# Attention steps placed behind every second half-item or value slot of the input projection

## The edit

The steps of an even m no longer stand behind their own half or slot; they stand behind the next one, ahead of the steps of the odd m. Nothing else changes: the same instructions, sizes, buffers and semaphores.

```diff
@@ the list of steps, key and query chunks
                         if half:
                             self.steps.append(("item", c, b))
-                        if m >= 0:
-                            self.steps += after[m]
+                        if m >= 0 and m % 2:
+                            self.steps += after[m - 1] + after[m]
                         m += 1
                 continue
             for s in range(VSLOTS):
@@ value chunks
                     if (3 * KC * (tile + 1) - 1) // (2 * KC) == s:
                         self.steps.append(("item", c, tile))
-                self.steps += after[m]
+                if m % 2:
+                    self.steps += after[m - 1] + after[m]
                 m += 1
```

## The program it belongs to

```python
proj = _rmsnorm(x, g) @ w                 # q_sb | k_sb | v_sb | q_dil | k_dil | v_dil
# heads A: stick-breaking attention
z = einsum('bqhd,bkhd->bhqk', q, k) * SCALE + sb_bias
log_1m = where(mask, log_sigmoid(-z), 0)
a = where(mask, exp(log_sigmoid(z) + reverse_cumsum(log_1m) - log_1m), 0)
o_a = a @ v
# heads B: dilated windows (128,1), (512,4), (2048,16), softmax with a position bias
o_b = combine_by_denominators(softmax(q @ k.T * SCALE + bias) @ v)
x = x + concat(_rmsnorm(o_a, g_sb), _rmsnorm(o_b, g_dil)) @ w_out
y = x + square(relu(_rmsnorm(x, g_mlp) @ w_up)) @ w_down    # then a last RMSNorm
```

## The kernel as it stood

| what | us |
|---|---|
| median of 3 runs (lowest to highest) | 506.65 (505.94 to 508.86) |
| the profiled execution | 505.97 |
| its span on the slowest core (core 5) | 504.4 |
| spans of all cores | 493.2 to 504.4 |
| TensorE matmuls busy | 457.3 (91%) |
| VectorE busy | 190.9 (38%) |
| ScalarE busy | 138.7 (27%) |
| GpSimd busy | 106.1 (21%) |

### One profiled run, no edit

The page is one execution under the profiler, slowest core; times in us unless marked ns, Lnnn a source line. Parts: engine busy times, 40 slices in busy tenths (PEclk is TensorE's granted clock), DMA queues, the critical chain, the costliest instruction groups (busy, mean ns, idle before and its releaser), DMA issues. The chain is left out here.

```text
span 504.4 us, 11911 instructions; the slowest of 8 cores (493.2 to 504.4 us)
## 1 busy us (share of the span) xinstructions
PE 457.3 (91%) x4570; PEld 417.8 (83%) x4570; DVE 190.9 (38%) x369; ACT 138.7 (27%) x296; POOL 106.1 (21%) x84
## 2 busy tenths in 40 slices
PE   0878689899999699969999999999799999999995
PEld 0877467888898689958989887888799999999995
DVE  1987793936644805304323140531212222200002
ACT  1745403454313244112414332253140000000001
POOL 1437504141312130071734306000000000000000
PEclk9979888999999889989999999999999999999999
DMA  7876946462676420895845283412999999995001
GB/s 196 262 239 161 266 128 176 114 188 81 226 226 196 136 85 1 134 241 172 268 129 173 84 270 74 136 41 64 330 332 343 340 336 347 346 348 195 1 1 44
DMA packets 28757, 93.73 MB, mean 186 GB/s; under 512 B 6624, under 2 KB 13536, under 8 KB 23792
## 3 DMA queue, kind: packets, MB, share of 16 engines
q1 hardware_dynamic: 22928, 74.91, 48.7%
q0 software_dynamic: 4800, 17.53, 11.7%
q10 hardware_dynamic: 976, 0.54, 0.4%
HBM read 91.39 MB, written 10.16 MB: 201 GB/s over the span
## 5 line engine op out<-in xcount | busy, mean ns | idle before, releaser
L665 PE MATMUL both_acc<-pr_x_parts,pr_w_parts 128*128 128x344 f32 x576 | 105.9, 337 | 7.1 <-POOL pr_w_parts L549 4.7
L665 PEld LDWEIGHTS both_acc<-pr_x_parts,pr_w_parts 128*128 128x128 f32 x576 | 94.6, 196 | 13.5 <-issue 11.7
L687 PE MATMUL both_acc<-pr_w_parts,pr_x_parts 128*128 128x256 f32 x768 | 102.6, 288 | 0.8 <-ACT at_V L1039 0.8
L687 PEld LDWEIGHTS both_acc<-pr_w_parts,pr_x_parts 128*128 128x128 f32 x768 | 94.9, 191 | 6.2 <-issue 5.3
L549 POOL TENSOR_TENSOR pr_w_parts<-ra_w_raw,pr_w_parts 128x1024 fp32r<-128x1024 f32 x15 | 36.2, 2415 | 54.4 <-PE at_misc L701 44.9
L1666 ACT ACTIVATE de_square<-de_x 128x136 f32<-128x136 f32 x8 | 2.1, 308 | 108.9 <-DVE de_x L1678 108.9
L1024 ACT ACTIVATE at_wT<-at_turned 128x512 f32<-128x512 f32 x32 | 19.1, 598 | 44.5 <-PE at_turned L733 44.4
L1640 PE MATMUL de_third<-de_h,de_w 128*128 128x136 f32 x256 | 30.0, 279 | 0.0
L1640 PEld LDWEIGHTS de_third<-de_h,de_w 128*128 128x128 f32 x256 | 29.8, 190 | 0.0
L977 ACT ACTIVATE pr_w_parts<-ra_w_raw 128x1024 fp32r<-128x1024 f32 x16 | 16.9, 1056 | 41.8 <-DMA ra_w_raw<-in_w_in 41.8
L1337 DVE STREAM_TRANSPOSE at_kT<-at_ring 128x1024 f32<-128x1024 f32 x21 | 25.8, 1232 | 3.3 <-DMA at_ring<-in_cache_sb_k,pr_k_rows 2.9
(11 more groups left out here) (188 smaller groups left out, 622.6 us busy)
## 6 DMA issues: line engine op xcount, KB each, us to landing
de_w<-in_w_rest SPq DMA_DIRECT2D x36, 1024.0 KB, 15.0
ra_w_raw<-in_w_in SPq DMA_DIRECT2D x16, 512.0 KB, 6.0
qu_w_query<-in_w_in SPq DMA_DIRECT2D x8, 512.0 KB, 10.3
at_stay<-by_distance SPq DMA_DIRECT2D x8, 512.0 KB
out<-in_win_k SPq DMA_DIRECT2D x8, 510.0 KB
out<-in_win_v SPq DMA_DIRECT2D x8, 510.0 KB
fi_x<-in_xT SPq DMA_DIRECT2D x8, 344.0 KB, 8.8
at_ring<-in_win_k SPq DMA_DIRECT2D x4, 512.0 KB, 5.5
```

Source lines behind the costliest of these rows:

```text
L665: last = pe.matmul(acc[:, i % 2, 0:BANK], w[:, kc, :], x[:, kc, cols], start=(kc == 0 and part == 0), stop=(kc == KC - 1 and part == 2))
L687: last = pe.matmul(acc[:, i % 2, 0:2 * P], x[:, kc, tile * P:(tile + 1) * P], w[:, :, kc, :], start=(kc == 0 and part == 0), stop=(kc == K ...
```

## Forecast, written ahead of the run

TensorE was taken as the bound, its matmuls busy 90% or more of nearly every projection slice. Terms 6.8 + 2.6 + 2.4 + 1 - 0.9 - 2 = +9.9 us, taken as +7: 513.5 us, range 508 to 520.

## Measured

The edit cost 2.9% of the run time.

The changed kernel takes 521.25 us (median of 4 runs, 518.94 to 523.66) against 506.51 us before: 1.0287 times as long, 95% interval 1.0238 to 1.0337, or 14.7 us more. The forecast was 513.5 us, 508 to 520.

What follows compares the result with a forecast made beforehand.

Steps and rivals of the forecast that it cites:

- a step that stands right behind its own producer: On TensorE, steps that now follow their producer at once wait for it: 6.8 us for turns, 2.6 us for sample's weights.
- Where the loss was sought: On TensorE: no work is taken away; each wait added or removed before the last value tile lies on the path.
- the copy of the sample's transposed weights: At sv 0 and sv 2, the product waits for two ScalarE copies of 382 ns and a start: 1.3 us each.
- The second such place: The other of sv 0 and sv 2, now followed at once by the product that reads it: 1.3 us of 2.6.
- key transposes behind scans: Key transposes queued behind scans: a wait estimated at 1 us.
- The neighbouring turns: Nine couples of turns back to back over eight pairs of heads; each second turn waits some 0.75 us, 6.8 us in all.
- The low halves of the value weights: Three value chunks get their last low half from GpSimd late, behind new values: about 0.8 us each, 2.4 us.
- The last turn: The step of m = 94 goes behind the last value tile and gives back 0.9 us.
- Older waits on VectorE: Existing waits of TensorE on VectorE may shrink by 2 us.
- The discount: Where two of the waits overlap one hides the other, so the sum of +9.9 us was taken as +7.

## Afterwards

### Why the prediction was wrong

In the list of steps, m numbers the halves of the key items and the slots of 16 matmuls of the value projection; a step written down for an even m moved back by one of them.

The direction was right (slower, forecast with a chance of 0.82), the size was half of the measured one: +7 us forecast, 513.5 us with a range up to 520, and 521.25 us measured. The main cause of the loss is a short copy on ScalarE that the change put behind an instruction waiting for a load: TensorE waited 7.1 us for it (median of the cores), where the forecast had 1.3 us. A second cause, 5.7 us, was not in the forecast. What it did foresee, a step that stands right behind its own producer, cost 5.2 us for the turns (the transposes of a pair of heads' weights) and 0.7 us for the sample's weights, so that +7 came near half of the loss is in part luck.

**Where the loss was sought.** The forecast said that no work changes, that only waits of TensorE count, and that each of them reaches the end. This held in the main: with the same instructions, the last value tile ended 14.8 us later (mean of eight cores) for 14.7 us in the kernel's time. It left out the clock: over the stretch where the loss arises, from the first slot of values to the last value tile, TensorE's idle time rose by 15.0 us, and its busy time by 1.5 us at a granted clock of 0.96 against 0.99. TensorE was busy for 90% or more in 19 of the 25 slices of the projection, not in nearly every one; nothing hangs on that.

**The step that failed: the copy of the sample's transposed weights, 1.3 us forecast, 7.1 us measured (3.2 to 10.2 by core).** The change puts the transposes of the sample's weights right ahead of the product that reads them. The forecast took the distance on TensorE between the two, added ScalarE's two copies of 0.38 us and their start, and never asked what stands ahead of these copies in ScalarE's own queue. The move carried them behind the split of a piece of weights into its high part, and that split waited 11.89 us for a load, on the slowest core. This is the main cause: with the split alone moved behind the copies, and TensorE's order as in the changed kernel, the wait fell to 0.7 us and the kernel from 521.25 to 516.83 us; with only the two steps of m = 50 (these transposes and a turn) moved in the kernel before, that kernel rose from 506.58 to 511.67 us. The Trainium skill (Perfetto Trace Analysis, Tensor Engine Instruction) says that ScalarE, VectorE and GpSimd are strict first-in, first-out; this trace agrees, with two copies of 0.65 us together that sat for over 9 us with their input ready. The 1.3 us themselves were too much: by the forecast's own rows the copy starts 0.09 us behind the transposes and two of them take 0.76, so about 0.9 us, and 0.7 us were measured where nothing stood in the way. The second such place was forecast at 1.3 us too and cost nothing: between the transposes and their product stand the scores of a pair of heads, 1.13 us of matmuls, which the forecast overlooked.

**The term that was missing: the first turn of three pairs of heads, 5.7 us.** A turn is four transposes of a pair's weights; the first one of a pair follows a chain of ScalarE and VectorE behind the pair's scores. The forecast allowed 1 us for key transposes behind scans, and that was the wrong wait: waits for key transposes went from 1.8 to 0.8 us in this stretch. The scores of three pairs stand at an even m and move back a slot, their first turn stands at an odd m and stays. In between lie gates on ScalarE and a scan of 2.29 and a product of 1.23 us on VectorE, in 4.05 us of value matmuls. With the scores and weights steps put back these waits were gone on all eight cores.

**The neighbouring turns, 6.8 us forecast, 5.2 us measured.** Two turns that stand back to back share one bank, so that the second waits for the copy of the first. The price was nearly right (0.75 us forecast, 0.84 to 0.89 each), the number was not: nine couples in the same list position, but three have other steps of TensorE between the two turns, such as a product with values of 1.97 us, and wait for nothing. With the turns put back alone the kernel took 516.42 us, 4.8 us less.

**The low halves of the value weights, 2.4 us forecast, 0 measured.** GpSimd does take 2.4 us to make one, but behind the new values that release it come scores of a pair of heads and of the sample and then the whole slot: in the trace of after it ran from 85.71 to 88.09 us, while the first slot ended at about 89.4.

**What was to be given back.** The last turn, moved behind the last value tile, was to give back 0.9 us; the last value chunk took 34.2 us against 34.6, so it was 0.4 us at most. Older waits on VectorE were to shrink by 2 us and shrank by 1.0; a wait for GpSimd, 1.7 us on the mean of the cores, went as well.

**The discount.** The terms summed to +9.9 us, and the forecast took +7 because waits would hide each other. They did not: waits of one engine that stand at different times add up, here to 7.3 + 5.7 + 5.3 us less 2.7 us of older waits, 15.6 us on the mean of the cores, where TensorE's idle time rose by 15.0 us.

With all three groups of steps put back together and the rest of the change kept, the kernel took 505.09 us, 0.9964 times before. The three account for the whole loss.

### What to carry to other kernels

A step that is moved in a list common to several engines changes its place in each of their queues; for every engine that has a part in it, ask what it now stands behind, and what that waits for. A cheap copy put behind an instruction that waits for a load inherits what is left of the load's latency. And count a distance in microseconds of what really stands between producer and consumer, not in slots: here three of nine couples of turns were covered by neighbours, and three turns that had not moved at all came to wait because their producers had.

### What the runs showed of the hardware

The granted clock of TensorE follows a long wait, and the projection behind it pays once more. Stretches of the kernel after on its slowest core, ahead of the 10 us wait, in it, behind it, and later (bounds, length, busy us of TensorE, its weight loads, VectorE, ScalarE, GpSimd, clock, DMA share, GB/s):

```profile
213.70:217.70 4.00, 4.00 (x29) 3.98 (x28) 1.33 (x4) 0.60 (x1) 0.00 (x0) 1.00 0.98 127
218.00:228.80 10.80, 0.89 (x8) 0.69 (x6) 0.38 (x1) 2.18 (x5) 4.70 (x3) 0.71 0.99 280
229.84:235.10 5.26, 5.26 (x28) 5.04 (x25) 0.00 (x0) 0.00 (x0) 3.68 (x3) 0.73 0.30 93
237.50:245.00 7.50, 7.50 (x63) 6.26 (x57) 2.50 (x3) 1.06 (x1) 1.89 (x2) 1.00 0.77 282
```

The 24 matmuls of an item took 5.33 us at a granted clock of 0.73, a mix of the two levels of 2.4 and 1.2 GHz, and 4.02 us ahead of the wait at 1.00. The Trainium skill (TensorE: Matmul & The Clock Gate, What's actually happening) has the same two levels and an idle engine at the lower one; the trace agrees. On the slowest core this is hardly a new cost, as the wait of 4.7 us in the kernel before did the same (clock 0.68 over the 5.4 us behind it). On the mean of the cores it is one, as three of them had no such wait: over the keys of the first three pairs of dilated heads TensorE was busy for 55.4 us against 54.2 before, and 54.2 again where the wait had been taken away by moving the split.

The load that ScalarE waited for landed 13.4 us after its issue, where the median of the page's loads of this kind is 6.8 us; the DMA engines were busy for 0.98 and 0.99 of the stretches ahead of its landing. Which of the transfers held it up was not tried. The same load was as slow in the kernel before (7.2 to 13.5 us by core, from its issue to the instruction that read it), so its lateness is no effect of the change.
